# Row additions of the sparse expert path spread to the end of the dense expert stage, and the last two blocks multiplied tile by tile

## The chip, the cores and the metric

One Trainium2 chip, one of its cores. The metric is the device time of one execution in microseconds (us), as the median of several runs. Engines are named as the profile names them: PE (TensorE matmuls), DVE (VectorE), ACT (ScalarE), POOL (GpSimd, which here only issues gathers) and SP (which here only issues DMAs).

## The reference

One encoder layer over 1024 tokens of width 1024 in float32: two attention branches (one dense, one in a window of 128 tokens), gated, projected and added to the residual stream `h`; then an expert layer with product keys; then a last norm. The expert layer and the norm, cut to what is touched here:

```python
# per token: 8 heads x 16 experts chosen of 16384, with softmax gates
u = jnp.take(u_tab, ek, axis=0)
a = jnp.einsum('cd,chkd->chk', xk, u)
w = gk * jax.nn.gelu(a, approximate=False)
vv = jnp.take(v_tab, ek, axis=0)
out = jnp.einsum('chk,chkd->cd', w, vv)
h = h + out
y = rmsnorm(h, g_final)
```

## The kernel before

The tokens are 8 tiles of 128, in four groups of 1, 2, 2 and 3 tiles. Each group goes through a front (queries, attention, gating, output projection, norm, search for the experts). The expert layer is done in two ways.

The first five tiles (`SLOTTED`) take the sparse path. Per tile there are 128 pairs of gathers: a row of `u_tab` and a row of `v_tab` for each of the 128 tokens (4 KB each, so 0.5 MB a gather). POOL issues them (L1686), into rings of four buffers each. DVE does a dot product with the gathered u rows (L1605) and, 20 slots later (`LAG`), adds the gathered v rows, weighted, to the tile's `hcur` (L1620). A slot of the generator `experts()` is one u gather, one v gather, one dot and one addition. There are 5 x 128 = 640 slots with a dot, and 20 more at the end that only add. Behind the last addition of a tile comes `final_norm` (ACT squares, DVE and ACT take the inverse root, DVE scales in L1634), and SP stores the tile (L670) and waits until it has landed.

The last three tiles (`DENSE`) take the dense path, with PE, after the last front. 96 short build steps make a matrix of gate weights, which goes to DRAM in pieces of 128 x 16 columns. Then 130 block steps: PE forms the scores of one block of 128 experts for all 384 tokens (L954), ACT applies GELU (L1229), DVE multiplies by the gates (L1598), and two steps later PE multiplies by the block's v rows and sums in PSUM (L962), three tiles of two banks. SP loads a block's u and v rows (L630, L631, 0.5 MB each) into a ring of seven, five blocks ahead, and every 16 blocks a 3 MB piece of the gates (L641). At the end each of the three tiles is added to the residual (L1628) and normed.

What interleaves the two: `schedule()` gives, for each step of the fronts and of the dense stage, how many slots come behind it, from estimated costs of the step (`front_steps`, `dense_steps`, `slots_at`). It searches one factor `lam` for which the 640 slots just fit. `merge()` draws that many slots from `experts()` behind each step, on DVE, ACT and SP alike, each in its own program order; POOL issues its gathers without regard to steps and is held only by its rings. What is left after the last step, the 20 additions, is drawn in a loop of its own.

```python
            for g in range(GROUPS):
                merge(g, front(g), slots)
            merge(GROUPS, dense(), slots)
            for _ in slots:
                pass
```

Of the kernel before, what the change touches and what calls it, by code (L numbers as in the profile page):

```python
# [24 lines left out]
P = 128  # L25
# [4 lines left out]
SIZES = [1, 2, 2, 3]  # L30
GROUPS = len(SIZES)
# [3 lines left out]
DENSE = SIZES[-1]  # L35
SLOTTED = NT - DENSE
XB = 4
NB = 128
DT = DENSE * P
TB = 4  # L40
NBATCH = DT // TB
# [3 lines left out]
NRING = 7  # L45
DBANK = [0, 2, 6]
# [8 lines left out]
SL = NH * TOPK  # L55
# [14 lines left out]
LAG = 20  # L70
ROOM = (1, 1, 0.95)
SEARCH_ROOM, BUILD_ROOM = 0, 0
# [73 lines left out]
def deferred(g):  # L146

    return 0 < g < GROUPS - 1


def front_steps(g):

    n = SIZES[g]
    out = [("q", 3.5, 4.0, 1 / n)] * (2 * n) + [("qb", 1.75 * n, 0.1, 0.5)] * NPAIR + [("qt", 0.11 * n + 0.3, 0.0, 0.0)] * NPAIR
    late = 5 * SIZES[g - 1] if g and deferred(g - 1) else 0
    out += [("scores a", 2.0, 0.8 + (2.6 if i < late else 0.0), 0.1) for i in range(2 * n * NH)]
    out += [("scores b", 0.8, 0.45, 0.1)] * (2 * n * NH) + [("end", 1.0, 0.3, 0.0)] * 6
    out += [("gate", 1.75 * n, 0.0, 0.5), ("branch", 0.88 * n, 0.3 * n, 0.25)] * (2 * DK) + [("wo", 3.5, 0.42, 1 / n)] * (4 * n)
    out += [("norm", 2.0, 3.0, 1.0)] * (n + 1) + [("sk", 1.0, 0.0, 0.0)]
    out += [("key", 0.9 * n, 0.0, 0.25)] * 2 + ([("key", 0.65 * n, 0.9 * n, 0.17)] * 4 + [("pair", 0.65 * n, 1.0 * n, 0.17)] * 2) * NH  # L160
    if not deferred(g):
        out += [("expert", 0.0, 3.2, 0.0)] * (4 * n)
    search = SEARCH_ROOM if g == GROUPS - 1 else ROOM[g - 1]
    return [(k, 1.24 * p, d, mb, search if k in ("norm", "sk", "key", "pair", "expert") else ROOM[g - 1]) for k, p, d, mb in out]


def dense_steps():
    n = DENSE
    return [("build", 0.95, 1.45, 0.26, BUILD_ROOM)] * NBATCH + [("block", 3.45 * n, 0.15 + 0.134 * n, 1.05 + 0.066 * n, 1.0)] * (NB + 2)


def slots_at(lam, p, d, mb, room):
    w = lam * room * max(p, 1.15 * d)
    return max(min((w - d) / 2.6, (0.39 * w - mb) / 1.05), 0.0)


def schedule():

    stages = [front_steps(g) for g in range(1, GROUPS)] + [dense_steps()]
    total = SLOTTED * SL  # L180
    lo, hi = 1.0, 8.0
    for _ in range(60):
        lam = (lo + hi) / 2
        if sum(slots_at(lam, *c) for st in stages for _, *c in st) < total:
            lo = lam
        else:
            hi = lam
    out, done, spent = [], 0, 0.0
    for i, steps in enumerate(stages):
        counts, heads = [], 0  # L190
        for k, *c in steps:
            spent += slots_at(hi, *c)
            assert k != "norm" or i == len(stages) - 2 or done >= SL * (min(sum(SIZES[:i + 2]), SLOTTED) - XB) + LAG
            heads += k == "scores a"
            known = i + 1 if not deferred(i) or heads >= 2 * NH else i
            upto = min(int(spent + 1e-6), SL * sum(SIZES[:known]), total)
            counts.append(upto - done)
            done = upto
        out.append(counts)
    out[-1][-1] += total - done  # L200
    return out


SLOTS = schedule()


# [10 lines left out]
def encoder_kernel(nc, x, g_mix, b_gate, q_norm_g, k_norm_g, rel_bias, sink, g_ffn, peer_u, peer_v, g_final,  # L217
# [19 lines left out]
    with ExitStack() as ctx:  # L237
        def sb(name, shape, dt=F32):
            return ctx.enter_context(nc.sbuf_tensor(name, shape, dt))

        def sem(name):
            return ctx.enter_context(nc.semaphore(name))

        ps = ctx.enter_context(nc.psum_tensor("ps", [P, 8, 512], F32))
# [19 lines left out]
        st = sb("st", [P, 64])  # L264
# [68 lines left out]
        pw = [arena[:, 6144:6144 + DT], arena[:, 6144 + DT:6144 + 2 * DT], rope[:, :, :, :].rearrange("p t a e -> p (t a e)")[:, 0:DT]]  # L333
# [67 lines left out]
        s_pm = sem("s_pm")  # L401
        s_dv = sem("s_dv")
        s_dout = sem("s_dout")
        s_out = [sem(f"s_out{i}") for i in range(2)]
        block = ctx.enter_context(nc.Block())
# [43 lines left out]
        def norm_slot(p):  # L449

            return (p - (NT - SIZES[0])) % GT
# [16 lines left out]
        def wait_free(eng, *ks):  # L468
            for b in range(NBK):
                uses = [SLOT[k][1] for k in ks if SLOT[k][0] == b]  # L470
                if uses:
                    eng.wait_ge(s_free[b], max(uses) + 1)
# [25 lines left out]
        def block_v(b):  # L498

            return ring[b % NRING][:, 1024:2048]  # L500
# [3 lines left out]
        def _(sp):  # L504
# [26 lines left out]
            for p in range(2, NT + 2):  # L531
                q = p - 2
                if q < NT - SIZES[0]:
                    T = ORDER[q]
                    wait_free(sp, ("nt", q, 0), ("nt", q, 1))
                    b = norm_slot(q)
# [126 lines left out]
            def load_expert_tile(t):  # L663
                b = t % 2
                sp.wait_ge(s_hs[b], 16 * (t // 2 + 1))
                sp.dma_start(hcur[:, b, :], h_r[t]).then_inc(s_hc[b], 16)

            def store_expert_tile(t):
                sp.wait_ge(s_y, t + 1)
                sp.dma_start(outr[t], hcur[:, t % 2, :]).then_inc(s_out[t % 2], 16)  # L670
                sp.wait_ge(s_out[t % 2], 16 * (t // 2 + 1))

            def experts():
                load_at = {}
                for t in range(SLOTTED):
                    load_at.setdefault(max((t - 1) * SL + LAG + 8 if t >= 2 else 0, SL * FIRST[GROUP[t]]), []).append(t)
                for m in range(SLOTTED * SL):
                    t, r = divmod(m - LAG - 8 - SL, SL)
                    if r == 0 and 0 <= t < SLOTTED - 1:
                        store_expert_tile(t)  # L680
                    for t in load_at.get(m, []):
                        load_expert_tile(t)
                    yield

            slots = experts()
            load_bias(0)
            for g in range(GROUPS):
# [13 lines left out]
        def _(pe):  # L701
# [236 lines left out]
            def gate_matrix(q):  # L938
                if q == 0:
                    wait_free(pe, *[("gt", tt) for tt in range(DENSE)])  # L940
                o = claim(("gm", q))
                pe.wait_ge(s_e, q + 1)
                pe.wait_ge(s_e_last, q + 1)
                for k in range(TB):
                    ins = pe.matmul(o.rearrange("p (i t) -> p t i", t=TB)[:, k, :], e2[:, q % 2, k, :], e1[:, q % 2, k, :], start=True, stop=True)  # L945
                full(ins, ("gm", q))

            def scores_of_block(b):
# [5 lines left out]
                    ins = pe.matmul(ps[:, 4 + b % 2, 0:DT], w[:, k, :], qxT[:, k, 0:DT], start=k == 0, stop=k == DK - 1)  # L954
                ins.then_inc(s_at, 1)

            def rows_of_block(b):
                pe.wait_ge(s_pm, b + 1)
                v = block_v(b)
                for tt in range(DENSE):  # L960
                    for j in range(2):
                        ins = pe.matmul(ps[:, DBANK[tt] + j, :], pw[b % 3][:, tt * P:(tt + 1) * P], v[:, j * 512:(j + 1) * 512],  # L962
                                        start=b == 0, stop=b == NB - 1)
                ins.then_inc(s_dv, 1)

            def dense():
                for q in range(NBATCH):
                    gate_matrix(q)
                    yield
                wait_free(pe, *LAST_GM)  # L970
                for b in range(NB + 2):
                    if b < NB:
                        scores_of_block(b)
                    if b >= 2:
                        rows_of_block(b - 2)
                    yield

            for g in range(GROUPS):
# [2 lines left out]
            for _ in dense():  # L981
                pass
# [284 lines left out]
        def _(dve):  # L1267
# [355 lines left out]
            def final_norm(t, h, rows):  # L1623

                if rows is None:
                    dve.nop(nofuse=True).then_inc(s_yd, 1)
                else:
                    dve.tensor_tensor(h, rows, h, ALU.add).then_inc(s_yd, 1)  # L1628
                dve.wait_ge(s_ysq, 2 * t + 1)
                dve.tensor_scalar(st[:, 41:42], st[:, 40:41], 1.0 / D, EPS, ALU.mult, ALU.add).then_inc(s_yd, 1)  # L1630
                dve.wait_ge(s_ysq, 2 * t + 2)
                dve.reciprocal(st[:, 43:44], st[:, 42:43]).then_inc(s_yr, 1)
                dve.wait_ge(s_yr, t + 1)
                dve.scalar_tensor_tensor(out=h, in0=h, scalar=st[:, 43:44], in1=gfin[:], op0=ALU.mult, op1=ALU.mult).then_inc(s_y, 1)  # L1634
                dve.wait_ge(s_y, t + 1)
                dve.nop(nofuse=True).then_inc(s_yq, 1)
# [26 lines left out]
            slots = experts()  # L1663
# [2 lines left out]
            merge(GROUPS, dense(), slots)  # L1666
            for _ in slots:
                pass
            dve.wait_ge(s_dv, NB)
            for tt in range(DENSE):  # L1670
                final_norm(SLOTTED + tt, hg[:, tt, :], ps[:, DBANK[tt]:DBANK[tt] + 2, :].rearrange("p b n -> p (b n)"))


# [70 lines left out]
```

## Time and profile before

| | |
|---|---|
| median of 3 runs | 3306.21 us (3301.63 to 3319.92) |
| the profiled execution's own time | 3309.08 us |
| its span | 3307.2 us |
| PE busy | 2836.0 us (86%) |
| DVE busy | 2431.4 us (74%) |
| POOL busy | 1458.3 us (44%) |
| ACT busy | 650.6 us (20%) |
| moved by the DMA | 1018.68 MB, mean 308 GB/s |
| dots, L1605 | 640, 1223 ns each |
| row additions, L1620 | 640, 1285 ns each |

The span reaches from the first instruction to the last; the execution's own time is 1.9 us more. The fronts fill the time to about 1640 us, the search of the last group and the build steps the time to 1899 us, the block steps the time to 3246 us, the rest is the tail. Busy shares of the whole span are averages over stages with different limits, so the stretches below are read one by one. The mean busy share of the 16 DMA engines can stand slightly above 1 in a stretch.

### The profile page before, as it was taken

The page shows a single profiled execution, that of the slowest core. Times are in us where ns is not written, and L with a number is a line of the kernel's source. Part 1 is how long each engine was busy: PE and PEld are TensorE (multiplying, and loading weights), DVE is VectorE, ACT ScalarE, POOL GpSimd, SP SyncE. Part 2 cuts the span into 40 slices and gives each one's busy share as a digit, 9 for nine tenths or more (in the row PEclk, how much of TensorE's full clock was granted, in tenths as well). Part 3 has the DMA queues.
Part 4 walks back from the last instruction along what each step waited for, and adds up shares of the span by engine and source line. Part 5 has one row for each costly group of instructions (what it writes and reads, how often), then busy time and mean ns, then how long its engine had stood idle before and what let it go on. Part 6 is the DMA issues. An engine that isn't in the chain of part 4 may idle for free.

```text
span 3307.2 us, 34706 instructions
## 1 busy us (share of the span) xinstructions
PE 2836.0 (86%) x11282; PEld 1869.5 (57%) x11282; DVE 2431.4 (74%) x5145; ACT 650.6 (20%) x1379; POOL 1458.3 (44%) x1284
## 2 busy tenths in 40 slices
PE   7897888787895959896765899999989999999992
PEld 5786667665685737554534645555445555555551
DVE  2316877699776889787699966777676767676776
ACT  2321441123411125410105800000000000000000
POOL 0000445314464125476200065656576666575664
PEclk9998989897897979998887999999999999999996
DMA  5346779956799548699512499999999999999996
GB/s 190 107 175 229 251 237 413 361 191 229 241 398 393 202 165 301 224 394 390 223 64 105 197 389 409 403 409 403 399 400 409 403 409 402 394 403 409 408 370 221
DMA packets 290191, 1018.68 MB, mean 308 GB/s; under 512 B 28963, under 2 KB 69179, under 8 KB 271836
## 3 DMA queue, kind: packets, MB, share of 16 engines
q0 software_dynamic: 184320, 671.17, 53.4%
q1 hardware_dynamic: 105692, 345.30, 27.2%
q8 instruction: 91, 1.49, 0.2%
q14 instruction: 88, 0.72, 0.1%
HBM read 978.60 MB, written 37.75 MB: 307 GB/s over the span
## 4 chain that ended last, share of the span: by engine, by line
PE 41%; DMA 21%; DVE 21%; issue 11%; ACT 3%; POOL 2%; SPq 1%; DVEq 0%; POOLq 0%; ACTq 0%
PE ps L954 11%; PE ps L962 11%; DMA vbuf<-in_peer_v_dram,idx 8%; DMA ubuf<-in_peer_u_dram,idx 8%; DVE hcur L1620 4%; PE ps L945 3%; PE ps L828 3%; PE ps L796 2%; DVE ubuf L1605 2%; DMA out_dram<-hcur 2%; PE ps L865 2%; PE ps L912 2%; PE ps L894 2%; PE ps L813 1%; POOL vbuf L1686 1%
## 5 line engine op out<-in xcount | busy, mean ns | idle before, releaser
L1686 POOL DMA_INDIRECT ubuf<-in_peer_u_dram,idx x640 | 740.8, 1157 | 1438.1 <-DVE a L1605 990.7
L1620 DVE SCALAR_TENSOR_TENSOR hcur<-vbuf,w,hcur 128x1024 f32<-128x1024 f32 x640 | 822.5, 1285 | 254.3 <-DMA vbuf<-in_peer_v_dram,idx 249.6
L1605 DVE CUSTOM_DVE_ANT_0 ubuf<-ubuf,xn 128x1024 f32<-128x1024 f32 x640 | 782.3, 1223 | 190.6 <-DMA ubuf<-in_peer_u_dram,idx 188.9
L1686 POOL DMA_INDIRECT vbuf<-in_peer_v_dram,idx x640 | 717.3, 1121 | 385.2 <-DVE hcur L1620 205.3
L954 PE MATMUL ps<-qxT,wbuf 128*128 128x384 f32 x1472 | 491.3, 487 | 5.7 <-DMA wbuf<-in_peer_v_dram 4.9
L954 PEld LDWEIGHTS ps<-qxT,wbuf 128*128 128x128 f32 x1472 | 280.0, 191 | 221.6 <-issue 42.7
L962 PE MATMUL ps<-wbuf,arena 128*128 128x512 f32 x744 | 331.1, 595 | 3.4 <-DVE arena L1598 3.4
L912 PE MATMUL ps<-qxT,wbuf 128*128 128x256 f32 (+2 forms) x1024 | 242.4, 393 | 14.2 <-DMA gwide<-in_skt_dram 12.6
L865 PE MATMUL ps<-gwide,wbuf 128*128 128x256 f32 (+2 forms) x1024 | 241.0, 390 | 2.7 <-ACT oT L1091 2.7
L962 PEld LDWEIGHTS ps<-wbuf,arena 128*128 128x128 f32 x744 | 141.8, 191 | 170.4 <-issue 150.3
L912 PEld LDWEIGHTS ps<-qxT,wbuf 128*128 128x128 f32 x1024 | 179.7, 199 | 60.4 <-DMA gwide<-in_skt_dram 13.4
L865 PEld LDWEIGHTS ps<-gwide,wbuf 128*128 128x128 f32 x1024 | 182.0, 198 | 53.6 <-ACT oT L1091 4.3
L954 PE MATMUL ps<-qxT,kv 128*128 128x384 f32 x576 | 194.5, 492 | 10.3 <-DMA kv<-in_peer_v_dram 10.3
L1229 ACT ACTIVATE arena<-ps 128x384 f32<-128x384 f32 x86 | 42.1, 490 | 817.4 <-PE ps L954 817.4
L796 PE MATMUL ps<-kv,qxT 128*128 128x512 f32 x256 | 142.8, 689 | 59.4 <-ACT arena L1068 32.6
L828 PE MATMUL ps<-kv,arena 128*128 128x64 f32 x1376 | 177.1, 279 | 2.3 <-ACT arena L1086 2.3
L828 PEld LDWEIGHTS ps<-kv,arena 128*128 128x128 f32 x1376 | 173.1, 201 | 2.9 <-ACT arena L1086 2.9
L954 PEld LDWEIGHTS ps<-qxT,kv 128*128 128x128 f32 x576 | 110.6, 192 | 96.3 <-issue 18.7
L894 PE MATMUL ps<-wbuf,gwide 128*128 128x256 f32 x512 | 117.3, 392 | 49.9 <-DVE gwide L1421 49.9
L962 PE MATMUL ps<-wbuf,rope 128*128 128x512 f32 x360 | 159.4, 592 | 0.0
L894 PEld LDWEIGHTS ps<-wbuf,gwide 128*128 128x128 f32 x512 | 100.4, 197 | 65.9 <-DVE gwide L1421 51.3
L945 PE MATMUL ps<-arena 128*128 128x128 f32 x768 | 110.4, 288 | 26.4 <-issue 22.5
(210 smaller groups left out, 3194.6 us busy)
## 6 DMA issues: line engine op xcount, KB each, us to landing
wbuf<-in_wpk_dram SPq DMA_DIRECT2D x114, 1024.0 KB, 7.9
wbuf<-in_ut_dram SPq DMA_DIRECT2D x92, 512.0 KB, 6.8
wbuf<-in_peer_v_dram SPq DMA_DIRECT2D x92, 512.0 KB, 9.4
kv<-in_ut_dram SPq DMA_DIRECT2D x36, 512.0 KB, 6.8
kv<-in_peer_v_dram SPq DMA_DIRECT2D x36, 512.0 KB, 9.3
g_scratch<-kv SPq DMA_DIRECT2D x16, 1024.0 KB, 3.8
gwide<-g_scratch SPq DMA_DIRECT2D x4, 3072.0 KB, 45.2
arena<-g_scratch SPq DMA_DIRECT2D x4, 3072.0 KB, 46.2
```

The lines of the kernel that those rows point to most:

```text
L796: ins = pe.matmul(ps[:, 6 * (a % 2) + b, :], q, kaT[:, b * 512:(b + 1) * 512], start=True, stop=True)
L828: ins = pe.matmul(ps[:, 4 + tile % 2, (n % NH) * HD:(n % NH + 1) * HD], pt[:, (b - lo) * P:(b - lo + 1) * P], vab[:, b, kind * P + half * ...
L865: ins = pe.matmul(o[:, 0:n * P], w[:, k, cols], nT[:, k, 0:n * P], start=k == 0, stop=k == DK - 1)
L894: ins = pe.matmul(o[:, 0:WC], mixT[:, k, tt * P:(tt + 1) * P], w[:, k, :], start=k == 0, stop=k == DK - 1)
L912: ins = pe.matmul(o[:, 0:n * P], w[:, k, (i % 2) * P:(i % 2 + 1) * P], qxT[:, k, 0:n * P], start=k == 0, stop=k == DK - 1)
L945: ins = pe.matmul(o.rearrange("p (i t) -> p t i", t=TB)[:, k, :], e2[:, q % 2, k, :], e1[:, q % 2, k, :], start=True, stop=True)
L954: ins = pe.matmul(ps[:, 4 + b % 2, 0:DT], w[:, k, :], qxT[:, k, 0:DT], start=k == 0, stop=k == DK - 1)
L962: ins = pe.matmul(ps[:, DBANK[tt] + j, :], pw[b % 3][:, tt * P:(tt + 1) * P], v[:, j * 512:(j + 1) * 512], start=b == 0, stop=b == NB - 1)
L1229: act.activation(pw[b % 3], ps[:, 4 + b % 2, 0:DT], ACT.Gelu).then_inc(s_gl, 1)
L1605: dve.tensor_tensor_reduce(ubuf[n % NU][:], ubuf[n % NU][:], xn[:, b, :], 1.0, 0.0, ALU.mult, ALU.add, a16[:, n // TOPK % 2, k:k + 1]).the ...
L1620: dve.scalar_tensor_tensor(out=h, in0=vbuf[n % NV][:], scalar=w16[:, n // TOPK % 2, n % TOPK:n % TOPK + 1], in1=h, op0=ALU.mult, op1=ALU.a ...
L1686: pool.indirect_dma_start(rows[n % ring][:], None, table[:, :], bass.IndirectOffsetOnAxis(indices[:, n:n + 1], 0)).then_inc(landed[n % rin ...
```

## The change

`schedule()` now counts 660 slots instead of 640, so the 20 slots that only add are spread too. It solves for the fronts' factor over all stages, and then for a factor of the dense stage alone over what is left (`balanced`). `dense_steps()` gives the last seven block steps (whose blocks' loads were issued before) no transfer time of their own. SP's generator runs to 660 slots as well. On PE, block step 128 no longer multiplies; the last step waits for both blocks' multiplies and then takes tile 0 of blocks 126 and 127, tile 1, tile 2, with a semaphore increment behind each tile; DVE waits for one tile at a time ahead of its norm.

Evaluated, the table gives the fronts of the second to fourth group 85, 82 and 108 slots before and 87, 84 and 110 after, the block steps 365 and 379. The last seven steps hold 20 before and 4 each after.

```diff
 def dense_steps():
     n = DENSE
-    return [("build", 0.95, 1.45, 0.26, BUILD_ROOM)] * NBATCH + [("block", 3.45 * n, 0.15 + 0.134 * n, 1.05 + 0.066 * n, 1.0)] * (NB + 2)
+    return [("build", 0.95, 1.45, 0.26, BUILD_ROOM)] * NBATCH + [
+        ("block", 3.45 * n, 0.15 + 0.134 * n, 1.05 + 0.066 * n if b + NRING < NB + 2 else 0.0, 1.0) for b in range(NB + 2)]
...
-def schedule():
-
-    stages = [front_steps(g) for g in range(1, GROUPS)] + [dense_steps()]
-    total = SLOTTED * SL
-    lo, hi = 1.0, 8.0
+def balanced(steps, slots):
+
+    lo, hi = 0.5, 8.0
     for _ in range(60):
         lam = (lo + hi) / 2
-        if sum(slots_at(lam, *c) for st in stages for _, *c in st) < total:
+        if sum(slots_at(lam, *c) for _, *c in steps) < slots:
             lo = lam
         else:
             hi = lam
+    return hi
+
+
+def schedule():
+
+
+    fronts, last = [front_steps(g) for g in range(1, GROUPS)], dense_steps()
+    total = SLOTTED * SL
+    lam = balanced([c for st in fronts + [last] for c in st], total + LAG)
     out, done, spent = [], 0, 0.0
-    for i, steps in enumerate(stages):
+    for i, steps in enumerate(fronts + [last]):
         counts, heads = [], 0
+        rate = lam if i < len(fronts) else balanced(last, total + LAG - done)
+        spent = spent if i < len(fronts) else float(done)
...
-    out[-1][-1] += total - done
+    out[-1][-1] += total + LAG - done
     return out
...
-                for m in range(SLOTTED * SL):
+                for m in range(SLOTTED * SL + LAG):
...
+            def row_products(b, tt):
+                v = block_v(b)
+                for j in range(2):
+                    ins = pe.matmul(ps[:, DBANK[tt] + j, :], pw[b % 3][:, tt * P:(tt + 1) * P], v[:, j * 512:(j + 1) * 512],
+                                    start=b == 0, stop=b == NB - 1)
+                return ins
+
             def rows_of_block(b):
                 pe.wait_ge(s_pm, b + 1)
-                v = block_v(b)
                 for tt in range(DENSE):
...
+                    ins = row_products(b, tt)
                 ins.then_inc(s_dv, 1)
+
+            def rows_of_last_two():
+
+                pe.wait_ge(s_pm, NB)
+                for tt in range(DENSE):
+                    row_products(NB - 2, tt)
+                    row_products(NB - 1, tt).then_inc(s_dv, 1)
...
-                    if b >= 2:
+                    if 2 <= b < NB:
                         rows_of_block(b - 2)
+                    if b == NB + 1:
+                        rows_of_last_two()
...
-            dve.wait_ge(s_dv, NB)
             for tt in range(DENSE):
+                dve.wait_ge(s_dv, NB - 2 + tt + 1)
                 final_norm(SLOTTED + tt, hg[:, tt, :], ps[:, DBANK[tt]:DBANK[tt] + 2, :].rearrange("p b n -> p (b n)"))
```

The instructions of DVE from the last multiply of a block (L1598) on, before; the two ISA rows are one dot, `x18` counts additions in a row:

```order
L1598 TENSOR_TENSOR arena<-arena 128x384
L1605 ISA ubuf,a<-ubuf,xn 128x1024
L1605 ISA a 128x1
L1620 SCALAR_TENSOR_TENSOR hcur<-vbuf,w,hcur 128x1024
...
L1620 SCALAR_TENSOR_TENSOR hcur<-vbuf,w,hcur 128x1024 x3
L1611 TENSOR_TENSOR w<-gates,ga 128x16
L1620 SCALAR_TENSOR_TENSOR hcur<-vbuf,w,hcur 128x1024 x18
L1630 TENSOR_SCALAR st<-st 128x1
```

The same place after, from the multiply of block 124 on (L1621 is the multiply now, L1643 the addition):

```order
L1621 TENSOR_TENSOR arena<-arena 128x384
L1643 SCALAR_TENSOR_TENSOR hcur<-vbuf,w,hcur 128x1024 x2
L1634 TENSOR_TENSOR w<-gates,ga 128x16
L1643 SCALAR_TENSOR_TENSOR hcur<-vbuf,w,hcur 128x1024 x2
L1621 TENSOR_TENSOR rope<-rope,arena 128x384
L1643 SCALAR_TENSOR_TENSOR hcur<-vbuf,w,hcur 128x1024 x4
L1621 TENSOR_TENSOR arena<-arena 128x384
...
L1643 SCALAR_TENSOR_TENSOR hcur<-vbuf,w,hcur 128x1024 x8
L1653 TENSOR_SCALAR st<-st 128x1
```

The additions without a dot stood behind the last block's multiply; now twelve of them stand between the multiplies of blocks 124 to 127 and eight behind the last.

SP at the head of the dense stage before, behind the build steps: the first two gate loads, the loads of blocks 5 and 7 (those of 6 and 8 read the same), and the store of tile 1:

```order
L641 DMA gwide<-g_scratch 128x24x256
L630 DMA kv<-in_ut_dram 128x1024
L631 DMA kv<-in_peer_v_dram 128x1024
...
L641 DMA arena<-g_scratch 128x24x256
L630 DMA wbuf<-in_ut_dram 128x1024
L631 DMA wbuf<-in_peer_v_dram 128x1024
...
L670 DMA out_dram<-hcur 128x1024
```

and after:

```order
L651 DMA gwide<-g_scratch 128x24x256
L640 DMA kv<-in_ut_dram 128x1024
L641 DMA kv<-in_peer_v_dram 128x1024
...
L651 DMA arena<-g_scratch 128x24x256
L680 DMA out_dram<-hcur 128x1024
L640 DMA wbuf<-in_ut_dram 128x1024
L641 DMA wbuf<-in_peer_v_dram 128x1024
```

The store has moved ahead of the loads of blocks 7 and 8, since six more slots are done before the dense stage.

SP at the gate load of block step 49, before, where the store of tile 2 and the load of tile 4's `hcur` follow it:

```order
L630 DMA kv<-in_ut_dram 128x1024
L631 DMA kv<-in_peer_v_dram 128x1024
L641 DMA gwide<-g_scratch 128x24x256
L670 DMA out_dram<-hcur 128x1024
L666 DMA hcur<-h_scratch 128x1024
```

and after:

```order
L680 DMA out_dram<-hcur 128x1024
L676 DMA hcur<-h_scratch 128x1024
L640 DMA wbuf<-in_ut_dram 128x1024
L641 DMA wbuf<-in_peer_v_dram 128x1024
...
L651 DMA gwide<-g_scratch 128x24x256
```

Store and gate load no longer stand side by side; three blocks' loads lie between them.

## Rows read from the trace of the kernel before

**Rows 1.** The page: span of the profiled execution.

```profile
span 3307.2 us, 34706 instructions
```

**Rows 2.** Stretches: length, PE, PEld, DVE, ACT, POOL busy, PEclk, DMA share, GB/s.

```profile
650.00:700.00 50.00, 45.42 (x233) 39.75 (x231) 49.65 (x280) 5.96 (x14) 9.23 (x9) 1.00 0.61 213
1500.00:1550.00 50.00, 22.45 (x73) 14.88 (x73) 37.68 (x52) 4.52 (x6) 32.11 (x29) 0.73 1.02 403
3150.00:3200.00 50.00, 50.00 (x137) 25.84 (x136) 36.44 (x46) 2.13 (x5) 33.74 (x29) 1.00 1.03 409
3246.00:3286.40 40.40, 0.17 (x1) 0.00 (x0) 25.77 (x21) 0.00 (x0) 21.50 (x17) 0.53 0.73 234
```

**Rows 3.** DMA of 1960 to 3180: total; issues with KB each, median us to landing.

```profile
DMA packets 148885, 493.60 MB, mean 405 GB/s; under 512 B 14567, under 2 KB 33141, under 8 KB 148832
wbuf<-in_peer_v_dram SPq DMA_DIRECT2D x84, 512.0 KB, 9.5
arena<-g_scratch SPq DMA_DIRECT2D x3, 3072.0 KB, 46.0
```

**Rows 4.** Timeline of PE, last steps: start, duration, instruction.

```profile
3225.40 5.32 PE L954 MATMUL ps<-qxT,wbuf 128*128 128x384 f32 x16
3235.71 10.46 PE L962 MATMUL ps<-wbuf,arena 128*128 128x512 f32 x24
```

**Rows 5.** Timeline of DVE, multiplies of three blocks in a row.

```profile
3082.93 0.55 DVE L1598 TENSOR_TENSOR arena<-arena 128x384 f32<-128x384 f32 x1
3093.17 0.55 DVE L1598 TENSOR_TENSOR rope<-rope,arena 128x384 f32<-128x384 f32 x1
3099.85 0.55 DVE L1598 TENSOR_TENSOR arena<-arena 128x384 f32<-128x384 f32 x1
```

**Rows 6.** Waits of DVE, 1900 to 3155: us in total, times, longest.

```profile
DVE arena L1598 <- ACT arena L1229: 10.4, 8, 2.4
DVE rope L1598 <- ACT rope L1229: 8.7, 5, 3.2
```

**Rows 7.** Timeline of DVE, the tail: last multiply, first and last late addition.

```profile
3231.28 0.56 DVE L1598 TENSOR_TENSOR arena<-arena 128x384 f32<-128x384 f32 x1 [2.70 <-ACT arena L1229]
...
3249.76 1.28 DVE L1620 SCALAR_TENSOR_TENSOR hcur<-vbuf,w,hcur 128x1024 f32<-128x1024 f32 x1 [0.92 <-DMA vbuf<-in_peer_v_dram,idx]
...
3285.11 1.28 DVE L1620 SCALAR_TENSOR_TENSOR hcur<-vbuf,w,hcur 128x1024 f32<-128x1024 f32 x1 [2.45 <-DMA vbuf<-in_peer_v_dram,idx]
```

**Rows 8.** The page's groups: busy, mean ns of one, idle before.

```profile
L1620 DVE SCALAR_TENSOR_TENSOR hcur<-vbuf,w,hcur 128x1024 f32<-128x1024 f32 x640 | 822.5, 1285 | 254.3 <-DMA vbuf<-in_peer_v_dram,idx 249.6
```

**Rows 9.** Waits of DVE, 3246 to 3290.

```profile
DVE hcur L1620 <- DMA vbuf<-in_peer_v_dram,idx: 13.9, 13, 2.5
```

**Rows 10.** Timeline of SP's queue at three stores: start, us in issuing.

```profile
1911.87 0.44 SPq L641 DMA_DIRECT2D arena<-g_scratch  x1
1924.21 23.97 SPq L630 DMA_DIRECT2D wbuf<-in_ut_dram  x1
...
1952.71 1.46 SPq L670 DMA_DIRECT2D out_dram<-hcur  x1
1976.50 0.33 SPq L630 DMA_DIRECT2D wbuf<-in_ut_dram  x1
...
2418.86 28.88 SPq L670 DMA_DIRECT2D out_dram<-hcur  x1
2466.50 0.32 SPq L666 DMA_DIRECT2D hcur<-h_scratch  x1
...
2895.37 0.43 SPq L670 DMA_DIRECT2D out_dram<-hcur  x1
2906.26 0.33 SPq L630 DMA_DIRECT2D wbuf<-in_ut_dram  x1
```

**Rows 11.** Timeline of PE at two late block loads; idle time before in brackets.

```profile
1968.98 6.84 PE L954 MATMUL ps<-qxT,wbuf 128*128 128x384 f32 x16 [3.56 <-DMA wbuf<-in_peer_v_dram]
2478.43 8.10 PE L954 MATMUL ps<-qxT,kv 128*128 128x384 f32 x16 [9.38 <-DMA kv<-in_peer_v_dram]
```

More of the change, by code:

```diff
@@ L187, in schedule @@
             hi = lam
+    return hi
[3 more added lines that the diff above has]
+    lam = balanced([c for st in fronts + [last] for c in st], total + LAG)
     out, done, spent = [], 0, 0.0
-    for i, steps in enumerate(stages):
+    for i, steps in enumerate(fronts + [last]):
         counts, heads = [], 0
+        rate = lam if i < len(fronts) else balanced(last, total + LAG - done)
+        spent = spent if i < len(fronts) else float(done)
         for k, *c in steps:
-            spent += slots_at(hi, *c)
-            assert k != "norm" or i == len(stages) - 2 or done >= SL * (min(sum(SIZES[:i + 2]), SLOTTED) - XB) + LAG
+            spent += slots_at(rate, *c)
+            assert k != "norm" or i == len(fronts) - 1 or done >= SL * (min(sum(SIZES[:i + 2]), SLOTTED) - XB) + LAG
             heads += k == "scores a"
             known = i + 1 if not deferred(i) or heads >= 2 * NH else i
-            upto = min(int(spent + 1e-6), SL * sum(SIZES[:known]), total)
+            upto = min(int(spent + 1e-6), SL * sum(SIZES[:known]), total + (LAG if i == len(fronts) else 0))
             counts.append(upto - done)
@@ L955, in scores_of_block @@
                 ins.then_inc(s_at, 1)
+            def row_products(b, tt):
[4 more added lines that the diff above has]
+                return ins
             def rows_of_block(b):
                 pe.wait_ge(s_pm, b + 1)
-                v = block_v(b)
                 for tt in range(DENSE):
-                    for j in range(2):
-                        ins = pe.matmul(ps[:, DBANK[tt] + j, :], pw[b % 3][:, tt * P:(tt + 1) * P], v[:, j * 512:(j + 1) * 512],
-                                        start=b == 0, stop=b == NB - 1)
+                    ins = row_products(b, tt)
                 ins.then_inc(s_dv, 1)
+            def rows_of_last_two():
[3 more added lines that the diff above has]
+                    row_products(NB - 1, tt).then_inc(s_dv, 1)
             def dense():
```

## The prediction

> **What bounds the kernel now.** I read the page's span, then the table of stretches, then the timelines of DVE and PE at the end, then DVE's waits in the dense stage, and at last the timeline of SP's queue. The span is 3307.2 us [rows 1]; the profiled run's own time is 3309.1 us, 1.9 more, and the median of the runs is 2.9 below that.
>
> In the dense stage PE is full and so is the DMA: 50.00 of 50 us of PE and 409 GB/s at a DMA share of 1.03 from 3150 on [rows 2], and 405 GB/s as the mean of 1220 us [rows 3]. The two balance closely. A block lasts 10.31 us on PE (the last scores start at 3225.40, and with the row products behind them the step is over at 3235.71) [rows 4]. DVE's multiply of one block (L1598) follows the last by 10.24 us where three slots lie between, by 6.68 us where two do [rows 5]. So a third slot costs about 3.5 us of DVE's and the gathers' time, and DVE gains some 0.1 us on PE in a block of three and 3.6 in a block of two. Before 3155 us DVE had to wait for a block's GELU only 10.4 + 8.7 = 19.1 us in 13 times [rows 6]: that is all the slack the stage has.
>
> After PE's last product (3235.71 + 10.46 = 3246.2) [rows 4] only a tail is left: row additions on DVE until 3285.11 + 1.28 = 3286.4, then four norms one after another, then a store to 3307.2 [rows 7]. In the additions' part the gathers feed DVE at 234 GB/s, with PE idle [rows 2].
>
> **The change, part by part.** Slot numbers come from evaluating `schedule()` in both texts: 85, 82, 108 slots in the last three front stages and 365 in the dense one before, 87, 84, 110 and 379 after. The last seven steps take 28 slots where they took 20; so of the 20 slots that trailed, eight go there, six to the fronts, six to the dense steps ahead of those seven.
>
> *The tail.* Before, 55.1 us pass from the last multiply (3231.28) to the end of the last addition (3286.4) [rows 7]. After, only eight additions stand between them. Floor: 8 x 1.285 us (the line's mean [rows 8]) = 10.3. Ceiling: the gather ring's pace as the tail shows it, 18 additions from 3249.76 to 3286.4, 2.03 us each [rows 7], = 16.3; 13.9 us of DVE's time there is waiting for the rows [rows 9]. I take four rows that have landed while DVE waited (5.1) and four at the ring's pace (8.1), plus the multiply's 0.56: 13.8. Gain 55.1 - 13.8 = **41.3 us**, between 38.2 and 44.3. The twelve additions of the three steps before cost 4 x 2.03 = 8.1 us a step at that pace, less than a block's 10.31, so PE covers them.
>
> *Products tile by tile.* The 24 instructions stay 10.46 us. PE no longer covers the last GELU and multiply by block 126's products: it waits for s_pm = 128. The multiply would end at 3231.84, PE comes there at 3235.71 [rows 4, 7], so nothing is lost while DVE is less than 3.9 us late; beyond that PE waits, but DVE's eight additions end later than PE anyway (3231.8 + 13.3 = 3245 and the hcur norm behind them, against 3246.2). For the same reason the norms do not run between the products: DVE gets to them when tiles 0 to 2 are done or nearly. I give this part 0. From the hcur norm on, the 3307.2 - 3286.4 = 20.8 us stay as they are.
>
> *Six slots in the fronts.* By the DMA, a slot is two gathers of 0.524 MB, 1.049 MB, at 409 GB/s 2.56 us. Bounds 0 and 6 x 2.56 = 15.4. Two of them fall into the gating and output stages, where the DMA is full (403 GB/s while PE is at 22.45 of 50 us [rows 2]): 5.1 us. Four fall into attention and retrieval, where DVE is busy 49.65 of 50 us at the worst [rows 2] but waits for PE and ACT elsewhere: 1.5 us each, between nothing and the 2.56. Together **+11 us**.
>
> *Six slots in the dense steps before the last seven.* Bounds again 0 and 15.4 us. They cost PE nothing as long as DVE's lateness stays below the cover, which is about two blocks less the multiply (PE waits for s_pm a full two blocks after the scores). 6 x 3.5 = 21 us of extra work stand against 19.1 us of slack [rows 5, 6]. I take 0 for PE and leave **+4 us** of lateness at the last multiply (0 to 10).
>
> The Trainium skill (DMA: Bandwidth & Descriptors, "Where 436 GB/s comes from") puts the ceiling of a core's DMA at 435 GB/s. The new steps ask for 2.85 x 1.049 + 1.049 for the block + 0.197 for its gates = 4.24 MB in 10.31 us, 411 GB/s; by that ceiling the twelve slots would be free and the kernel would come out as in the second rival. The trace never holds more than 409 in the stretch of [rows 2], with the engines counted as full; I go by the row.
>
> *SP's queue.* SP waits for each store of a finished tile to land before it issues the next block's load. Before, the store of tile 2 stands directly behind a 3 MB gate load; it leaves at 2418.86 and SP issues again at 2466.50, and PE starves 9.38 us with the next group at 8.10 instead of 5.32 us [rows 4, 10, 11]: 12.2 us. After, that store stands three blocks ahead of the gate load, as the store of tile 3 does before, which took 2895.37 to 2906.26 without a stall [rows 10]. Gain 12.2. But the store of tile 1 moves ahead of block 7's load, right behind the second gate load, issued at 1911.87. Block 7's load was held from 1924.21 by 23.97 us behind that same gate load, and the store then took 1952.71 to 1976.50 = 23.8 us [rows 10]. So the store leaves near 1946, lands near 1970, and block 7's rows land 9.5 us (the median of the v loads [rows 3]) later, near 1979 instead of 1969, where PE already waited 3.56 us [rows 11]: +10.5, between 0 and some 50. Net **-2 us**.
>
> Sum: -41.3 + 11 + 0 + 4 - 2 = -28 us: 3281 us against the profiled run's 3309.1, 3278 against the median. I say 3279.
>
> **The rivals.**
>
> *The DMA was the bound all along.* For it: a share of 1.03 nearly everywhere [rows 2, 3]. Then all twelve slots are paid in full, 12 x 2.56 = 30.7 us: -41.3 + 30.7 + 4 - 2 = -9 us, 3300. Against it: DVE's 19.1 us of waiting for GELUs.
>
> *The twelve slots are free.* Slack in the fronts and the dense stage takes all, and the first store costs nothing: -41.3 - 12.2 = -53.5, 3255. For it: PE, not the DMA, sets 10.31 us in most blocks. Against it: DVE at 49.65 of 50.
>
> *SP blocked at the head of the dense stage.* If the store of tile 1 lands only when two gate loads, 3 MB each at 46 us from issue to landing [rows 3], have landed one after the other from the second's issue at 1912 on [rows 10], and its own 24 us have passed, that is at 1912 + 92 + 24 = 2028, block 7 lands at 2037. PE has been ready since 1968.98 - 3.56 = 1965.4 [rows 11] and loses 72 us where it lost 3.56. That is 58 more than the 3.56 + 10.5 assumed: -28 + 58 = +30, 3337. It decides against the change from a landing of the store near 1998 on. Against it: block 7's own load stood behind the same two gate loads and got through by 1969 [rows 11].
>
> **How the numbers follow.** The forecast has 0.55, within 3264 to 3293 on its own; the full price 0.20; the free slots 0.18; the blocked queue 0.07. Half a per cent, 16.5 us, is about what a measurement of this kernel can tell from no change: below 3290 is faster, above 3323 slower. The forecast and the free slots lie below 3290 but for some 0.02 that the forecast loses; the full price mostly between. Faster 0.72, same 0.21, slower 0.07. The range of 8 in 10 takes in both middle rivals: 3252 to 3306.
>
> **What would show it.** Right: the last addition of hcur ends some 14 us after the last L1598, the end lies 35 us after that multiply and not 76; the fronts end about 11 us later; the stall of 9.38 us is gone and one of 10 to 15 us stands at block 7; the four norms still follow one another behind PE's last product. Wrong: DVE's multiply so late that PE waits for it in many blocks (the DMA's price), PE idle for tens of us near 1970 (the store), or a dense stage no later than before (free slots).

## The result and the profile after

The changed kernel takes **3295.63 us** (median of 20 runs, 3288.56 to 3304.49) against 3311.57 us of the kernel before beside it (20 runs). The ratio is 0.9954 with a 95% interval of 0.9943 to 0.9964: 15.2 us, where 28 were forecast. The profiled execution takes 3297.98 us, its span is 3296.1, so the traced pair is 11.1 us apart. Its parts, read from the timelines (the block steps count from the first scores to the GELU of block 123, behind which the last four steps are the same; "lateness" is how long after its GELU the last multiply starts):

| | before | after | difference | forecast |
|---|---|---|---|---|
| up to the first scores | 1899.3 | 1912.0 | +12.7 | +11 |
| block steps | 1290.2 | 1302.4 | **+12.2** | 0, and -2 from SP's queue |
| lateness of the last multiply | 0.0 | 1.8 | +1.8 | +4 |
| last multiply to last addition | 55.1 | 17.4 | -37.8 | -41.3 |
| norms and store | 20.8 | 20.8 | 0 | 0 |
| span | 3307.2 | 3296.1 | -11.1 | -28 |

The tail of after, from DVE's timeline (start, duration, instruction, idle time and releaser in brackets), answers to [rows 7]:

```profile
3257.95 0.55 DVE L1621 TENSOR_TENSOR arena<-arena 128x384 f32<-128x384 f32 x1
3258.56 1.28 DVE L1643 SCALAR_TENSOR_TENSOR hcur<-vbuf,w,hcur 128x1024 f32<-128x1024 f32 x1
...
3274.02 1.28 DVE L1643 SCALAR_TENSOR_TENSOR hcur<-vbuf,w,hcur 128x1024 f32<-128x1024 f32 x1 [2.44 <-DMA vbuf<-in_peer_v_dram,idx]
...
3278.29 1.28 DVE L1657 SCALAR_TENSOR_TENSOR hcur<-hcur,st,gfin 128x1024 f32<-128x1024 f32 x1
3279.72 1.23 DVE L1651 TENSOR_TENSOR oT<-ps,oT 128x1024 f32<-128x1024 f32 x1
```

and PE's, which answers to [rows 4]:

```profile
3255.44 5.31 PE L970 MATMUL ps<-kv,rope 128*128 128x512 f32 x12
3260.59 10.46 PE L970 MATMUL ps<-wbuf,arena 128*128 128x512 f32 x24
```

Eight additions stand behind the last multiply, and the last ends at 3275.3. PE goes into the 24 products without a wait and is done at 3271.05; the first tile's norm (L1651) comes only at 3279.72, so no norm runs between products.

The block steps are where the forecast gain went. The waits of PE in them, 1895 to 3190 us (us in total, times, longest), first before, then after:

```profile
PE ps L954 <- DMA kv<-in_peer_v_dram: 10.3, 2, 9.4
PE ps L954 <- DMA wbuf<-in_peer_v_dram: 4.9, 3, 3.6
PE ps L962 <- DVE arena L1598: 3.4, 2, 2.0
PE ps L962 <- DVE rope L1598: 0.4, 1, 0.4
```

```profile
PE ps L970 <- DVE arena L1621: 21.6, 5, 8.7
PE ps L970 <- DVE rope L1621: 4.9, 3, 2.6
PE ps L964 <- DMA wbuf<-in_peer_v_dram: 0.8, 1, 0.8
PE ps L964 <- DMA kv<-in_peer_v_dram: 0.7, 1, 0.7
```

Late block loads nearly vanish (15.2 us to 1.5), but PE now waits 26.5 us for DVE's multiply where it waited 3.8. DVE's own waits of 1900 to 3160 us show why; the first list answers to [rows 6], with two more lines of before:

```profile
DVE hcur L1620 <- DMA vbuf<-in_peer_v_dram,idx: 180.8, 190, 2.3
DVE ubuf L1605 <- DMA ubuf<-in_peer_u_dram,idx: 134.8, 174, 2.2
DVE arena L1598 <- ACT arena L1229: 11.4, 9, 2.4
```

```profile
DVE hcur L1643 <- DMA vbuf<-in_peer_v_dram,idx: 184.4, 216, 2.3
DVE ubuf L1628 <- DMA ubuf<-in_peer_u_dram,idx: 146.9, 169, 2.3
DVE arena L1621 <- DMA gwide<-g_scratch: 17.9, 1, 17.9
```

DVE waits over 300 us for gathered rows in either kernel, and after the change never again for a GELU: the slack of [rows 6] is gone. The 17.9 us stand at the head of the stage: DVE's first multiply waits there for the first gate load. It starts 17.1 us behind the first scores before and 20.5 us after, so 3.3 us of PE's longer waits come from that load and not from the slots in the block steps. DVE's first multiply and PE's wait for it, before and after:

```profile
1916.45 0.56 DVE L1598 TENSOR_TENSOR arena<-arena,gwide 128x384 f32<-128x384 f32 x1 [2.15 <-DMA gwide<-g_scratch]
1917.06 7.11 PE L962 MATMUL ps<-wbuf,arena 128*128 128x512 f32 x12 [2.03 <-DVE arena L1598]
```

```profile
1932.46 0.56 DVE L1621 TENSOR_TENSOR arena<-arena,gwide 128x384 f32<-128x384 f32 x1 [17.86 <-DMA gwide<-g_scratch]
1933.08 7.26 PE L970 MATMUL ps<-wbuf,arena 128*128 128x512 f32 x12 [5.36 <-DVE arena L1621]
```

The DMA is as full as it was; in the stretch of 1170 us (length, PE, PEld, DVE, ACT, POOL, PEclk, DMA share, GB/s) it moves 404 GB/s before and 403 after, and PE's idle time grows from 16.9 to 22.8 us:

```profile
1960.00:3130.00 1170.00, 1153.11 (x3115) 593.03 (x3114) 838.88 (x1082) 65.17 (x141) 728.10 (x630) 0.99 1.03 404
```

```profile
1960.00:3130.00 1170.00, 1147.19 (x3094) 588.78 (x3093) 840.33 (x1084) 65.39 (x140) 736.33 (x634) 0.99 1.02 403
```

The largest wait has this history, from DVE's and PE's timelines of after:

```profile
2824.69 0.55 DVE L1621 TENSOR_TENSOR arena<-arena 128x384 f32<-128x384 f32 x1
...
2836.28 1.22 DVE L1628 CUSTOM_DVE_ANT_0 ubuf<-ubuf,xn 128x1024 f32<-128x1024 f32 x1 [1.26 <-DMA ubuf<-in_peer_u_dram,idx]
...
2838.85 1.28 DVE L1643 SCALAR_TENSOR_TENSOR hcur<-vbuf,w,hcur 128x1024 f32<-128x1024 f32 x1 [1.34 <-DMA vbuf<-in_peer_v_dram,idx]
2840.05 0.55 DVE L1621 TENSOR_TENSOR rope<-rope,arena 128x384 f32<-128x384 f32 x1
2841.40 1.23 DVE L1628 CUSTOM_DVE_ANT_0 ubuf<-ubuf,xn 128x1024 f32<-128x1024 f32 x1 [0.80 <-DMA ubuf<-in_peer_u_dram,idx]
...
2857.84 1.28 DVE L1657 SCALAR_TENSOR_TENSOR hcur<-hcur,st,gfin 128x1024 f32<-128x1024 f32 x1
2859.35 0.56 DVE L1621 TENSOR_TENSOR arena<-arena 128x384 f32<-128x384 f32 x1 [0.22 <-DVE hcur L1657]
```

```profile
2859.96 8.03 PE L970 MATMUL ps<-wbuf,arena 128*128 128x512 f32 x12 [8.72 <-DVE arena L1621]
```

Two multiplies with three slots between them lie 15.36 us apart here, 5.12 us a slot, where [rows 5] have 10.24 us for the same three slots. Both the dot and the addition wait for their rows. The next multiply, with three slots and a tile's final norm ahead of it, comes 19.3 us later, and PE, at 10.31 us a block, runs out of cover. The wait costs more than its 8.72 us: the twelve products behind it take 8.03 us instead of 5.31, and the mean granted clock is 0.67 from 2856 to 2870 us, between the levels of 1.2 and 2.4 GHz, and 1.00, the level of 2.4, in the 10 us after that. Over all block steps, PE is busy for 1274.2 us where it was 1271.3 with the same products, so the 12.2 us are nearly made up of +22.7 (waits for the multiply), -13.7 (late block loads) and +3.0 (slower products).

SP's queue had been held by a gate load and then let its block loads go together (start, us in issuing):

```profile
2782.53 19.62 SPq L640 DMA_DIRECT2D wbuf<-in_ut_dram  x1
2802.20 1.73 SPq L641 DMA_DIRECT2D wbuf<-in_peer_v_dram  x1
2803.97 1.45 SPq L640 DMA_DIRECT2D wbuf<-in_ut_dram  x1
...
2808.46 1.46 SPq L641 DMA_DIRECT2D kv<-in_peer_v_dram  x1
```

At 410 GB/s in total, one slot (1.049 MB) in 5.12 us is 205 GB/s: the gathers get half while block loads are pending beside them. The queues show it themselves, q0 with POOL's gathers and q1 with SP's loads (packets, MB, share of the engines), in the 15.36 us between the two multiplies, 2824.69 to 2840.05:

```profile
DMA packets 1727, 6.29 MB, mean 410 GB/s; under 512 B 191, under 2 KB 191, under 8 KB 1727
q0 software_dynamic: 869, 3.17, 51.6%
q1 hardware_dynamic: 858, 3.13, 51.1%
```

and from 2785 to 2810, while the gate load is moving:

```profile
q0 software_dynamic: 2086, 7.59, 77.6%
q1 hardware_dynamic: 2206, 2.26, 26.3%
```

The gate load itself leaves the gathers three quarters of the bytes, as its packets are some 1 KB each (2.26 MB in 2206). It is the block loads held up behind it that then take half. The Trainium skill (DMA: Bandwidth & Descriptors, "Queues, rings and completion order") says that each DMA engine takes turns, packet by packet, between the queue rows that have work. The nearly equal packet counts of the two queues in both stretches agree with it.

### The profile page after: what moved, and what is told of

It is laid out like the page before. It is cut to its first block, busy times and chain, and to the rows that moved or that the text cites. A ratio compares the mean times of both kernels' runs of the same rounds, so it can differ in the third digit from the quotient of the medians.

```text
span 3296.1 us, 34706 instructions
## 1 busy us (share of the span) xinstructions
PE 2859.5 (87%) x11282; PEld 1882.7 (57%) x11282; DVE 2430.5 (74%) x5145; ACT 651.3 (20%) x1379; POOL 1463.2 (44%) x1284
## 4 chain that ended last, share of the span: by engine, by line
DMA 25%; issue 14%; DVE 8%; PE 5%; POOL 4%; ACT 0%; POOLq 0%; DVEq 0%; SPq 0%; ACTq 0%
DMA vbuf<-in_peer_v_dram,idx 19%; DMA ubuf<-in_peer_u_dram,idx 6%; PE ps L955 3%; DVE hcur L1643 3%; POOL vbuf L1709 2%; POOL ubuf L1709 2%; DVE ubuf L1628 1%; PE ps L922 1%; PE ps L904 1%; DMA gwide<-g_scratch 0%; DVE arena L1540 0%; DVE arena L1541 0%; DVE arena L1498 0%; DVE arena L1490 0%; DVE arena L1491 0%
## 5 line engine op out<-in xcount | busy, mean ns | idle before, releaser
L1709 POOL DMA_INDIRECT ubuf<-in_peer_u_dram,idx x640 | 720.7, 1126 | 1402.4 <-DVE a L1628 953.1
L1643 DVE SCALAR_TENSOR_TENSOR hcur<-vbuf,w,hcur 128x1024 f32<-128x1024 f32 x640 | 822.7, 1285 | 264.6 <-DMA vbuf<-in_peer_v_dram,idx 260.4
L1709 POOL DMA_INDIRECT vbuf<-in_peer_v_dram,idx x640 | 742.3, 1160 | 404.8 <-DVE hcur L1643 231.6
L970 PE MATMUL ps<-kv,arena 128*128 128x512 f32 x288 | 129.3, 599 | 5.5 <-DVE arena L1621 5.5
```

What stands on the lines that cost most here:

```text
L1643: dve.scalar_tensor_tensor(out=h, in0=vbuf[n % NV][:], scalar=w16[:, n // TOPK % 2, n % TOPK:n % TOPK + 1], in1=h, op0=ALU.mult, op1=ALU.a ...
L1709: pool.indirect_dma_start(rows[n % ring][:], None, table[:, :], bass.IndirectOffsetOnAxis(indices[:, n:n + 1], 0)).then_inc(landed[n % rin ...
```

## The experiments

Four kernels, three of them with the slots written out as numbers, ask whether it is the count of slots in the block steps that costs, or the order of the work around them. These four have 660 slots in all.

**Undoing PE's and DVE's part.** The schedule of after, the end of PE and the norms of before:

```diff
-                    if 2 <= b < NB:
+                    if b >= 2:
                         rows_of_block(b - 2)
-                    if b == NB + 1:
-                        rows_of_last_two()
...
+            dve.wait_ge(s_dv, NB)
             for tt in range(DENSE):
-                dve.wait_ge(s_dv, NB - 2 + tt + 1)
```

> The changed kernel with the last two blocks multiplied block by block again, and the norms waiting for all of it. Theory 'price of a slot' (each slot moved ahead of the last seven block steps costs about 2 us, since the DMA is full there; the tail's gain is from the slots alone): no difference to the changed kernel, ratio to before 0.995, four norms one after another behind the last addition as there. Rival 'tiles' (the part of the change on PE took or gave some of the time): 4 us or more away from it, 0.994 or 0.997.

Measured: 3297.69 us, ratio 0.9948 (0.9934 to 0.9963); block steps 1301.8, last multiply to last addition 16.2. It can't be told from the changed kernel (0.9954), so the products tile by tile are worth nothing that shows here, and the gain is the schedule's.

**Only the last seven steps.** Fronts (275) and block steps (345) as before, 40 slots in the last seven steps:

```diff
-SLOTS = schedule()
+SLOTS = [fronts of before, 275] + [[0] * NBATCH + [345 as before] + [5, 6, 6, 6, 6, 6, 5]]
```

> The changed kernel with a table of slots of its own: fronts (275 slots) and the block steps before the last seven (345) as in the kernel before, all 40 others in the last seven steps. 'Price of a slot': first scores near 1899 and the stage up to the last seven steps as before, no waits of PE for the multiply there; in the last seven 20 full slots at 2.6 us, 20 additions at 2.0 and seven multiplies, 96 us from 3180, so the last addition near 3276, end near 3297, ratio 0.997. Rival 'order' (the dense stage grew by 12 us because stores, gate loads and norms now meet at other steps, not because of the slots): the same here, since the order is also the one before; it is told apart by the next two.

Measured: 3301.57 us, ratio 0.9959 (0.9943 to 0.9975). The block steps take 1290.8 us, those of before. But the last multiply is 17.4 us late, and PE waits for it, as its timeline shows:

```profile
3236.50 5.31 PE L970 MATMUL ps<-kv,rope 128*128 128x512 f32 x12
3259.01 13.06 PE L970 MATMUL ps<-wbuf,arena 128*128 128x512 f32 x24 [17.20 <-DVE arena L1621]
```

Forty slots don't fit into seven steps. The products of two blocks put together here have no work left on PE to cover a late multiply.

**Twelve slots in the block steps, none in the fronts.**

```diff
-SLOTS = schedule()
+SLOTS = [fronts of before, 275] + [[0] * NBATCH + [357 spread evenly] + [4] * 7]
```

> Fronts as in the kernel before (275 slots), 357 slots spread evenly over the block steps before the last seven, 4 in each of the last seven. 'Price of a slot': first scores near 1899, twelve more slots than before in the block steps, each 2.0 to 2.6 us, so PE's last product 25 to 31 us later than before (3271 to 3277), last addition some 17 us behind the last multiply, end near 3300, ratio 0.997. 'Order': the dense stage 0 to 12 us longer than before, end near 3275 to 3287, ratio 0.990 to 0.994.

Measured: 3304.49 us, ratio 0.9963 (0.9950 to 0.9977); block steps 1307.8. They are 17.6 us longer than before for twelve slots, which lies above the 0 to 12 of the rival 'order'. The theory missed in its parts: the first scores came at 1910.8 and not near 1899, with the fronts of before, and PE's last product came 35.6 us later than before, not 25 to 31, as the last multiply was 8.6 us late.

**Six slots in the fronts, none added to the block steps.**

```diff
-SLOTS = schedule()
+SLOTS = [fronts of after, 281] + [[0] * NBATCH + [345 as before] + [4, 5, 5, 5, 5, 5, 5]]
```

> Fronts as in the changed kernel (281 slots), the block steps before the last seven as in the kernel before (345), 34 slots in the last seven. 'Price of a slot': first scores near 1912, the block steps then as long as before (1336 us from the first scores to the last two blocks' products, against 1349 after the change), a tail some 9 us longer than the changed kernel's, end near 3293, ratio 0.996. 'Order' (the order of SP's queue at the head is the changed one here): 1349 us again, end near 3305, ratio 0.999.

Measured: 3298.05 us, ratio 0.9951 (0.9936 to 0.9966). The block steps take 1284.7 us, 5.5 less than before with the same 345 slots; the last multiply is 12.9 us late and the last additions end 20.7 behind it. This kernel has the new order of stores (tile 2's well ahead of the gate load). So the new order is worth 5.5 us net, with six slots more in the fronts, and the count is what costs. The same stage in the other kernels:

| slots in the block steps | order of stores | us |
|---|---|---|
| 345 | old | 1290.2, 1290.8, 1290.4 |
| 345 | new | 1284.7, 1284.8 |
| 351 | new | 1302.4, 1301.8, 1301.6 |
| 357 | new at tile 2, old at tile 1 | 1307.8 |

Kernels alike in this stage agree within 0.8 us. The six slots cost 17.2 us, 2.9 each, above the 2.56 that was the upper bound of the forecast; the next six 5.9. So there is no fixed price of a slot: it depends on where the slot falls.

**Half the bytes of the v gathers.** Is it the bytes, or DVE's own time? Both kernels gather only half of each v row; DVE does all its instructions:

```diff
-                pool.indirect_dma_start(rows[n % ring][:], None, table[:, :], ...
+                table, wide_to = (table, D) if kind == "u" else (table.rearrange("e (a d) -> (e a) d", a=2), D // 2)
+                pool.indirect_dma_start(rows[n % ring][:, 0:wide_to], None, table[:, :], ...
```

> The kernel before with every gather of a v row cut to half a row (0.26 MB instead of 0.52), from the table seen as half rows; the sums are therefore not the reference's. DVE's and PE's instructions stay. Theory 'bytes' (the DMA is what the slots of the dense stage are short of): the 123 steps from the first to the 124th GELU last 1268 us, PE's own pace, to 1275, against 1284.8, and DVE waits for the GELU in most blocks. Rival 'DVE' (DVE's own instructions fill the stage): 1285 us as before.

> The changed kernel with the same half v rows. 'Bytes': the same 123 steps last 1268 to 1275 us against 1297.0, no more than 2 us from the kernel before with half rows, and PE waits for the multiply 8 us or less in them instead of 26.5; the six more slots are then free there. 'DVE': 1297 us again, 12 more than the kernel before with half rows.

Measured: 3243.98 us (ratio 0.9780, 0.9759 to 0.9801) with the schedule of before and 3219.43 us (0.9714, 0.9693 to 0.9734) with that of after. The block steps take 1267.7 and 1269.9 us: the six slots cost 2.2 us instead of 12.2. In both, PE is busy all the time, and DVE waits for GELUs again; the stretch and DVE's waits (1895 to 3139) with the schedule of after:

```profile
1960.00:3130.00 1170.00, 1170.00 (x3180) 603.94 (x3179) 835.27 (x1117) 65.60 (x144) 748.00 (x653) 1.00 0.93 339
```

```profile
DVE arena L1621 <- ACT arena L1252: 186.1, 65, 5.0
DVE rope L1621 <- ACT rope L1252: 91.0, 33, 5.0
```

With the same 1.25 us instructions on DVE, the price goes with the bytes. It is the transfers that make the slots dear, not DVE's time. Fewer bytes and rows that land sooner come together in this edit, so it does not part the rate of the DMA from the depth of the four buffers. Where the transfers are hidden, the change gains 24.6 us.

**Without six of the eight gate loads.** This kernel multiplies by the first two gate pieces throughout:

```diff
                 if c >= 2:
-                    sp.wait_ge(s_pm, RB * (c - 1))
+                    return
...
-                        dve.wait_ge(s_gc[c % 2], 16 * (c // 2 + 1))
+                        dve.wait_ge(s_gc[c % 2], 16)
```

> The changed kernel with only the first two of the eight 3 MB gate loads, whose pieces are then used again (the products are not the reference's). It takes 18.9 MB from the stage. 'Bytes': 123 steps in 1268 to 1278 us, PE's waits for the multiply gone but for the first, end near 3275, ratio 0.989. 'DVE': 1297 us, ratio 0.995. If only the loads' bursts matter and not the bytes, the same as 'bytes', so this run tells what bursts and bytes give together.

Measured: 3258.58 us, ratio 0.9836 (0.9813 to 0.9858). The block steps take 1270.2 us, and of PE's waits for the multiply only the first, of 5.0 us, is left, the one at the first gate load:

```profile
PE ps L970 <- DVE arena L1621: 5.0, 1, 5.0
```

The peaks of DVE's lateness come with the gate loads. Bytes and bursts go together in this edit (18.9 MB less), so it doesn't say which of the two counts.

**Eight buffers under the last twenty additions.** The four u buffers are idle by then:

```diff
+                j = n - (SL - LAG) if kind == "v" and t == SLOTTED - 1 else -1
+                if j >= 4 and j % 8 >= 4:
+                    rows, landed = ubuf, s_w_row
```

> The changed kernel whose last 20 gathers of v rows use eight buffers instead of four: the four u buffers, idle by then, take every second group of four. Theory 'ring' (the 2.0 us of an addition in the tail come from four buffers and a gather's time to land): from the last multiply to the last addition 11 us instead of 17.4, the multiply no longer late (1.8 us before), end 8 us earlier, ratio 0.993. Rival 'gather' (POOL's issue or the DMA's rate sets the pace): 16 to 18 us again, ratio 0.995.

Measured: 3285.33 us, ratio 0.9918 (0.9900 to 0.9936), **faster than both kernels**. The last additions end 11.9 us behind the last multiply instead of 17.4, and DVE's waits for rows there fall from 6.5 to 1.0 us. In after:

```profile
DVE hcur L1643 <- DMA vbuf<-in_peer_v_dram,idx: 6.5, 7, 2.4
```

and with eight buffers:

```profile
DVE hcur L1652 <- DMA vbuf<-in_peer_v_dram,idx: 0.6, 3, 0.2
DVE hcur L1652 <- DMA ubuf<-in_peer_v_dram,idx: 0.4, 1, 0.4
```

**Eight buffers with the block steps relieved, and eight buffers in the kernel before.** The same edit in the kernel with 281 and 345 slots, and in the kernel before:

> front281 with eight buffers under the last twenty additions, the four idle ones of u beside the four of v. In front281 the block steps took 1279.2 us instead of 1297.0, but the last multiply came 12.9 us late and the last additions ended 20.7 us behind it, and its time stayed at 0.9951. Theory, the pace of four buffers eats the gain: the multiply is late because the steps ahead of it wait for rows, so eight buffers take the lateness below 4 us and the last additions to 12 us, and the ratio comes to 0.988 to 0.992, below the 0.9918 of the changed kernel with eight buffers. Rival, the lateness comes from the six slots too many in the last seven steps whatever the ring: lateness stays above 9 us, only the 5 us of the last additions are won, and the ratio is 0.993 to 0.995.

> The kernel before, its schedule as it is, with eight buffers under the twenty additions that trail. Theory, the tail of before is paced by four buffers: its 18 late additions go from 2.03 us to some 1.4 each, the 55.1 us from the last multiply to the last addition become 42 to 45, and the ratio is 0.996 to 0.997, so that the change's move of the twenty slots is still worth 13 to 16 us on top. Rival, the tail of before waits for something else (the end of PE's products, the dots): it stays above 50 us and the ratio is 0.998 or more. A third: eight buffers let the additions follow DVE's own 1.28 us from the last multiply on, the tail is 28 us or less, and the whole change is worth nothing beside this edit: a ratio of 0.992.

Measured, the first: 3289.99 us, ratio 0.9935 (0.9915 to 0.9955). Its block steps take 1284.8 us again, but the last multiply is still 10.9 us late and PE waits 6.9 us for it. The rival holds: 34 slots are too many for the last seven steps whatever the ring.

Measured, the second: 3303.69 us, ratio 0.9968 (0.9952 to 0.9985). The tail shortens from 55.1 to 48.9 us. That lies between the first two expectations, and the third falls. The first 18 us behind the last multiply go to six dots with additions among them, which the ring hardly touches, and the last 17 additions take 1.80 us each (3254.44 to 3285.04), not 1.4. What holds them at 1.80 with eight buffers stays open. Against this kernel the changed one with eight buffers is still some 0.5% faster, so the change isn't a substitute for more buffers: the two add up.

## Why the prediction was right or wrong

The forecast of 3279 us was off: the gain is 15.2 us and not 28. The 3295.6 us lie between the forecast and the first rival, nearer to the rival, and in the prediction's middle band, 3290 to 3323, which it gave 0.21.

- **The step that failed: "Six slots in the dense steps", taken at 0 for PE.** The block steps grew by 12.2 us net, and the six slots cost 17.2 us against the same order of stores. The prediction's own working spoke against the 0: its new steps ask for 411 GB/s where [rows 2] hold 409 and [rows 3] 405, and its 21 us of extra work are more than the 19.1 us of slack. The slack of 19.1 us [rows 6] was real, but it was a sum over the whole stage. In before DVE was back in time at some blocks and up to 20 us late at others, after the change up to 26; PE doesn't wait for a mean, it waits at the peaks. The peaks stand behind the gate loads and at a tile's norm, where a slot took 5.12 us instead of 3.5 in the stretch shown, and there the last of the cover went. The term's upper bound, 6 x 2.56, was too low too: a third slot holds DVE for 3.5 us [rows 5], not 2.56. For these six slots the first rival ("the DMA was the bound all along") was the better reading, and the halved gathers show its cause.
- **SP's queue, -2 net: both parts were mis-sized.** The stall of 9.38 us [rows 11] went as forecast: tile 2's store now takes 2403.63 to 2414.95. But with the same 345 slots only 5.5 of the 12.2 us were kept, as PE's waits for DVE rose from 3.8 to 12.8 us. Of these 9.0 us, 5.4 stand at the head of the stage, for which the forecast had no term: the first gate load lands 22.4 us behind the first scores there, and 17.0 before. In all six kernels of whole rows with 281 slots in the fronts it lands 19.9 to 22.7 us behind them, in the four with 275 slots 17.0 to 17.4; what delays it stays open. Two waits of 2.26 and 1.01 us come behind the place of the old stall. They fit with DVE having caught up while PE stood: in before the multiply is 7.7 us late at block 54 and 0.5 at block 55, whose scores the stall delayed; without the stall it is 21.8 us late at block 55. The +10.5 us for tile 1's store did not come. SP goes on at 1967.13, near the 1970 of the forecast, but PE gets to block 7 at 1981.42 without a wait, where in before it was ready at 1965.4 [rows 11]: the longer fronts (12.7 us) and the first wait for the multiply (5.4 us instead of 2.0) had moved PE by 16 us. The step set a transfer's time in the changed kernel against PE's time in the old one.
- **The tail, -41.3: -37.8.** The mechanism was right, the size just beyond the near end (38.2). The eight additions take 16.7 us, 2.09 each, the ring's pace all along: only the first row had landed ahead, where the forecast took four, since DVE was itself waiting for rows just before the last multiply.
- **The fronts, +11: right in the traced pair by chance.** From the start of group 2's front to the first scores, four executions with 275 slots take 1597.5 to 1607.9 us, six with 281 slots 1604.7 to 1611.6; the means are 6.7 apart. The pair shown is one of the widest.
- **The products tile by tile, 0: right**, and so was "the norms do not run between the products".
- **Lateness, +4: 1.8.**

With the fronts at 6.7, the sum is 6.7 + 12.2 + 1.8 - 37.8 = -17, against -15.2 measured.

The prediction weighed a DMA ceiling of 435 GB/s, which the Trainium skill states (DMA: Bandwidth & Descriptors, "Where 436 GB/s comes from"), and by which the twelve slots would have been free. The trace does not reach it with this mix of gathers and loads: with the engines counted as full it moves 403 to 410 GB/s in the stretches shown, and the slots in the block steps were paid.

## What to carry to other kernels

Slack that is summed over a stage does not pay for work added to it: look for the place where the late engine is latest, and ask whether the new work falls there too. A stall that goes may have been the time in which another engine caught up, so look at that engine's own lateness before the whole gain is taken. Where a tail waits for transfers with an engine idle, first give it the buffers that have become free: it cost a few lines here and stood on top of the schedule's gain.

## What the runs showed of the hardware

- A slot's two gathers took 5.12 us while block loads were pending beside them, with half of the 410 GB/s, and a third slot about 3.5 us otherwise [rows 5]. Behind the gate load shown, the half lasted from 2815 to 2840 us (5.18 MB of gathers, 5.04 of loads).
- Two queues with work pending shared by packets and not by bytes: 869 and 858 packets beside block loads, which is half of the bytes each, and 2086 and 2206 while the gate load moved in packets of some 1 KB, which left the gathers 7.59 of 9.85 MB.
- With v rows of half the size the DMA is still counted busy at 0.93 of the time while it moves only 339 GB/s, where whole rows give 403 at 1.02: the share falls less than the bytes.
- Kernels with the same slots and order repeat their block steps within 0.8 us from one traced execution to the next, while the time at which group 2's front starts, which no kernel here touches, varies from 296.8 to 308.4 us. A difference of 10 us in the fronts cannot be read from one pair of traces.
